# Retention block on eight cores: order of the first loads, rotary tables per tile, and the group norm's root on GpSimd

### What does this kernel compute?

```python
def hybrid_layer(x, ...):                      # x: (8, 4096, 1024) float32
    h = rmsnorm(x, ln_mix)
    z = h @ w_in                               # q | k | v | g | pool channels u | gate logits
    qh = rotary(q) * 128 ** -0.5; kh = rotary(k)
    ret = retention_chunkwise(qh, kh, v)       # 4 heads, key 128, value 256, chunks of 128
    mu = mean(ret, -1); var = mean(square(ret - mu), -1)
    ret_n = (ret - mu) * rsqrt(var + 1e-6) * gn_gain
    y_ret = (silu(g) * ret_n) @ w_ret_up
    y_pool = multiscale_pool(u, pool_w, pool_scale) @ w_pool_up   # windows 2, 4, 8, 16
    gates = sigmoid(gate_logits + b_gate)
    x = x + (gates[..., :D] * y_ret + gates[..., D:] * y_pool) @ w_o
    h2 = rmsnorm(x, ln_mlp)
    return x + square(relu(h2 @ w_up)) @ w_down
out = rmsnorm(hybrid_layer(x, ...), ln_final)
```

### Which lines change?

- Loads at the start: GpSimd issues weight chunk 0 only when block 0 of x has landed, and the other chunks only when block 3 has. SyncE issues blocks 4 to 7 of x when block 3 has landed, and the last two gain rows when chunk 3 has.
- Rotary tables: the host lays cosine and sine out per tile, as 128 rows of 1024 floats, and one DMA brings both; before, two DMAs gathered runs of 64 floats.
- Group norm: VectorE stops at mean and variance. GpSimd adds epsilon, raises to the power -0.5, negates the mean and multiplies it by the root (`group_rstd`). VectorE's integer seed with two Newton steps is gone.
- GpSimd's order: `pooling` is cut into its four groups, and the eight `group_rstd` of a tile stand between them and the weight loads.

```diff
@@ -288,8 +287,7 @@
             def load_angles(s):
                 if s > 0:
                     sp.wait_ge(*free("k", s - 1, 7))
-                sp.dma_start(out=cst[:, 0], in_=cos_d[s * TT:(s + 1) * TT, :].rearrange("(c p) f -> p c f", p=128)).then_inc(l_cos, 16)
-                sp.dma_start(out=cst[:, 1], in_=sin_d[s * TT:(s + 1) * TT, :].rearrange("(c p) f -> p c f", p=128)).then_inc(l_sin, 16)
+                sp.dma_start(out=cst[:].rearrange("p t b f -> p (t b f)"), in_=ang_d[s]).then_inc(l_ang, 16)
 
             def load_residual(s, half):
                 sp.wait_ge(*free("pool", s, half, 7))
...
@@ -313,9 +311,12 @@
             sp.dma_start(out=cf[:], in_=cf_d).then_inc(l_cf, 16)
             sp.dma_start(out=cbt[:], in_=cb_d).then_inc(l_cb, 16)
             for tb in range(NTB):
+                if tb == 4:
+                    sp.wait_ge(l_x0[3], 16)
                 sp.dma_start(out=xr[tb], in_=x_block(0, tb)).then_inc(l_x0[tb], 16)
             load_row(0)
             load_angles(0)
+            sp.wait_ge(l_ring[3], 16)
             load_row(1)
             load_row(2)
             for s in range(NT):
...
@@ -576,7 +577,7 @@
                 act.wait_ge(s_nmr, NTB * s + i + 1)
                 for h in range(H):
                     o_ = bank("o", s, i, h // 2)[:, (h % 2) * 256:(h % 2 + 1) * 256]
-                    ins = act.activation(out=o_, in_=o_, func=AF.Identity, scale=gy[:, h:h + 1], bias=nmr[:, h:h + 1])
+                    ins = act.activation(out=o_, in_=o_, func=AF.Identity, scale=rstd[:, h:h + 1], bias=nmr[:, h:h + 1])
                 ins.then_inc(s_idn, 1)
 
             def step(s, kind, i):
...
@@ -729,8 +730,7 @@
                     dve.wait_ge(s_rot, n - 1)
                 if j == 0 and tb == 0:
                     dve.wait_ge(s_sg, 16 * (s + 1))
-                    dve.wait_ge(l_cos, 16 * (s + 1))
-                    dve.wait_ge(l_sin, 16 * (s + 1))
+                    dve.wait_ge(l_ang, 16 * (s + 1))
                 dve.wait_ge(*full(*name))
                 dve.tensor_tensor(out=t1, in0=pv, in1=cosb, op=ALU.mult)
                 dve.tensor_tensor(out=t2[:, :, 0, :], in0=pv[:, :, 1, :], in1=sinb, op=ALU.mult)
...
@@ -749,18 +749,11 @@
                         dve.wait_ge(*full("o", s, i, h // 2))
                     ins = dve.bn_stats(out=bst[:, h, :], in_=bank("o", s, i, h // 2)[:, (h % 2) * 256:(h % 2 + 1) * 256])
                 chain(ins)
+                if NTB * s + i > 0:
+                    dve.wait_ge(s_nmr, NTB * s + i)
                 for h in range(H):
                     ins = dve.bn_aggr(out=mv[:, h, :], in_=bst[:, h, :])
-                chain(ins)
-                chain(dve.tensor_scalar(out=gv, in0=mv[:, :, 1], scalar1=EPS, scalar2=None, op0=ALU.add))
-                chain(dve.tensor_single_scalar(out=gt.bitcast(I32), in_=gv.bitcast(I32), scalar=1, op=ALU.arith_shift_right))
-                chain(dve.tensor_scalar(out=gy.bitcast(I32), in0=gt.bitcast(I32), scalar1=-1.0, scalar2=MAGIC, op0=ALU.mult, op1=ALU.add))
-                chain(dve.tensor_scalar(out=gh, in0=gv, scalar1=-0.5, scalar2=None, op0=ALU.mult))
-                for _ in range(2):
-                    chain(dve.tensor_tensor(out=gt, in0=gy, in1=gy, op=ALU.mult))
-                    chain(dve.scalar_tensor_tensor(out=gt, in0=gt, scalar=1.0, in1=gh, op0=ALU.mult, op1=ALU.mult))
-                    chain(dve.scalar_tensor_tensor(out=gy, in0=gt, scalar=1.5, in1=gy, op0=ALU.add, op1=ALU.mult))
-                dve.scalar_tensor_tensor(out=nmr, in0=mv[:, :, 0], scalar=-1.0, in1=gy, op0=ALU.mult, op1=ALU.mult).then_inc(s_nmr, 1)
+                ins.then_inc(s_agg, 1)
 
             def swish(s, i):
                 dve.wait_ge(s_idn, NTB * s + i + 1)
...
@@ -884,28 +878,41 @@
                 pool.tensor_tensor(out=dv[:, :, 0, :], in0=t1[:, :, 0, :], in1=t2[:, :, 0, :], op=ALU.subtract)
                 pool.tensor_tensor(out=dv[:, :, 1, :], in0=t1[:, :, 1, :], in1=t2[:, :, 1, :], op=ALU.add).then_inc(s_rot, 1)
 
-            def pooling(s, half):
-                for g in range(4):
...
-                pool.tensor_copy(out=uh[:, :, 0:16], in_=uh[:, :, 512:528]).then_inc(s_carry, 1)
+            def group_rstd(s, i):
+
+                n = NTB * s + i
+                if n > 0:
+                    pool.wait_ge(s_idn, n)
+                pool.wait_ge(s_agg, n + 1)
+                pool.tensor_scalar(out=gv, in0=mv[:, :, 1], scalar1=EPS, scalar2=None, op0=ALU.add).then_inc(s_rstd, 1)
+                pool.wait_ge(s_rstd, 3 * n + 1)
+                pool.tensor_tensor(out=rstd, in0=gv, in1=mhalf.broadcast_to([128, H]), op=ALU.pow).then_inc(s_rstd, 1)
+                pool.tensor_scalar(out=nmean, in0=mv[:, :, 0], scalar1=-1.0, scalar2=None, op0=ALU.mult).then_inc(s_rstd, 1)
+                pool.wait_ge(s_rstd, 3 * n + 3)
+                pool.tensor_tensor(out=nmr, in0=nmean, in1=rstd, op=ALU.mult).then_inc(s_nmr, 1)
+
+            def pooling(s, half, g):
+                src = uh[:, g, :]
+                dst_ = pbf[:, g, half * HT:(half + 1) * HT]
+                pool.wait_ge(*free("pu", s, 0, half, g))
...
+                ins.then_inc(s_pbf, 1)
+                pool.wait_ge(s_pbf, 8 * s + 4 * half + g + 1)
+                if g == 3:
+                    pool.tensor_copy(out=uh[:, :, 0:16], in_=uh[:, :, 512:528]).then_inc(s_carry, 1)
 
             def mix(s, half, cb):
                 m1 = scr[:, (cb % 2) * 1024:(cb % 2) * 1024 + 512]
...
@@ -923,21 +930,41 @@
                         pool.wait_ge(*full(*last_group(p - NRING)))
                     pool.dma_start(out=ring[p % NRING][:], in_=wall_d[p % NCH]).then_inc(l_ring[p % NRING], 16)
 
-            load(0, 0, 1, 2)
+            pool.wait_ge(l_x0[0], 16)
+            load(0, 0)
+            pool.wait_ge(l_x0[3], 16)
+            load(0, 1, 2, 3)
             pool.dma_start(out=pwb[:].rearrange("p g d -> p (g d)"), in_=pw_d).then_inc(l_pw, 16)
-            load(0, 3, 4)
+            load(0, 4)
             pool.wait_ge(l_cf, 16)
+            pool.wait_ge(s_init, 5)
             for s in range(NT):
                 load(s, 5, 6)
                 for j in range(2):
                     for tb in range(NTB):
                         rotary(s, j, tb)
                     load(s, 7 + 2 * j, 8 + 2 * j)
+                group_rstd(s, 0)
+                group_rstd(s, 1)
                 load(s, 11)
-                pooling(s, 0)
-                load(s, 13, 12)
-                pooling(s, 1)
-                load(s, 14, 15)
+                pooling(s, 0, 0)
+                group_rstd(s, 2)
+                pooling(s, 0, 1)
+                pooling(s, 0, 2)
+                group_rstd(s, 3)
+                pooling(s, 0, 3)
+                load(s, 13)
+                pooling(s, 1, 0)
+                group_rstd(s, 4)
+                pooling(s, 1, 1)
+                load(s, 12)
+                pooling(s, 1, 2)
+                group_rstd(s, 5)
+                pooling(s, 1, 3)
+                load(s, 14)
+                group_rstd(s, 6)
+                load(s, 15)
+                group_rstd(s, 7)
                 for half in range(2):
                     for cb in range(8):
                         mix(s, half, cb)
...
@@ -997,7 +1024,8 @@
         cb[:, 128 + h * 128:128 + (h + 1) * 128] = np.diag(gam[h] ** idx * DK ** -0.5)
         cb[:, 640 + h * 128:640 + (h + 1) * 128] = np.diag(gam[h] ** (-idx))
     cb = cb.astype(ml_dtypes.bfloat16)
-    return cosT, sinT, cb
+    ang = np.ascontiguousarray(np.stack([cosT, sinT]).reshape(2, NT, NTB, 128, 64).transpose(1, 3, 0, 2, 4)).reshape(NT, 128, 2 * NTB * 64)
+    return ang, cb
 
 
 def _prep(x, ln_mix, w_in, b_gate, gn_gain, w_ret_up, pool_w, pool_scale, w_pool_up, w_o, ln_mlp,
```

More of the change, by code:

```diff
@@ L27 @@
 GAM = [1.0 - 2.0 ** (-5.0 - h) for h in range(H)]
-MAGIC = 1597463007.0
 C_G, C_Q, C_V0, C_K, C_V1, C_GA0, C_PU, C_GA1, C_RET0, C_POOL, C_RET1, C_WO = 0, 2, 3, 4, 5, 6, 7, 8, 11, 12, 13, 14
@@ L153, in build_program @@
     wall_d = nc.dram_tensor("wall", [NCH, 128, 4096], F32, kind="ExternalInput").ap()
-    cos_d = nc.dram_tensor("cosT", [SEQ, 64], F32, kind="ExternalInput").ap()
-    sin_d = nc.dram_tensor("sinT", [SEQ, 64], F32, kind="ExternalInput").ap()
+    ang_d = nc.dram_tensor("ang", [NT, 128, 2 * NTB * 64], F32, kind="ExternalInput").ap()
     cf_d = nc.dram_tensor("cf", [128, 240], F32, kind="ExternalInput").ap()
@@ L204, in build_program @@
         l_res = [sem("l_res%d" % i) for i in range(NTB)]
-        l_cos, l_sin = sem("l_cos"), sem("l_sin")
+        l_ang = sem("l_ang")
         l_cf, l_cb, l_pw = sem("l_cf"), sem("l_cb"), sem("l_pw")
@@ L216, in build_program @@
         s_sbf = sem("s_sbf")
-        s_gn, s_nmr, s_idn = sem("s_gn"), sem("s_nmr"), sem("s_idn")
+        s_gn, s_agg, s_rstd, s_nmr, s_idn = sem("s_gn"), sem("s_agg"), sem("s_rstd"), sem("s_nmr"), sem("s_idn")
         s_pl, s_pbf, s_carry = sem("s_pl"), sem("s_pbf"), sem("s_carry")
@@ L249, in build_program @@
```

(30 more changed lines are left out.)

### What does the profiler show before the change?

How to read it: one execution, slowest core, us unless ns; L and a number is a source line. 1 busy time by engine, 2 the same in 40 slices (tenths; PEclk the granted TensorE clock), 3 DMA queues, 4 the chain that set the end, 5 groups by cost and what they waited for, 6 DMA issues and landing times.

```text
span 1956.9 us, 29298 instructions; the slowest of 8 cores (1955.5 to 1956.9 us)
## 1 busy us (share of the span) xinstructions
PE 1893.6 (97%) x9760; PEld 908.4 (46%) x9760; DVE 966.5 (49%) x1908; ACT 714.7 (37%) x1277; POOL 539.5 (28%) x613
## 2 busy tenths in 40 slices
PE   2999999999999999999999999999999999999998
PEld 1445444444445544444444554444444454444443
DVE  2447653343635856134464675523465477543225
ACT  1456514123345543312244661422224466141112
POOL 0135432112022732311103454122101445321220
PEclk9999999999999999999999999999999999999999
DMA  9444565355646356446384445654557244553532
GB/s 192 99 64 80 106 147 91 57 107 95 135 81 105 58 113 142 75 82 121 61 183 67 77 70 126 130 86 75 104 105 148 44 78 74 123 100 58 87 65 86
DMA packets 41583, 190.64 MB, mean 97 GB/s; under 512 B 12000, under 2 KB 12256, under 8 KB 25056
## 3 DMA queue, kind: packets, MB, share of 16 engines
q0 software_dynamic: 18576, 134.36, 42.1%
q1 hardware_dynamic: 22864, 54.43, 8.8%
HBM read 306.34 MB, written 16.78 MB: 165 GB/s over the span
## 4 chain that ended last, share of the span: by engine, by line
PE 94%; DMA 2%; DVE 1%; issue 1%; ACT 1%; SPq 0%; DVEq 0%; ACTq 0%
PE ps L349 88%; DMA gx<-x 2%; PE ps L355 2%; PE ps L411 1%; PE ps L412 1%; PE ps L424 1%; ACT ps L579 1%; PE ps L399 0%; PE ps L391 0%; PE ps L382 0%; DVE xn L697 0%; DVE stat L750 0%; ACT Sbf L573 0%; SPq L316 0%; ACT gx L634 0%
## 5 line engine op out<-in xcount | busy, mean ns | idle before, releaser
L349 PE MATMUL ps<-ring,hT 128*128 128x512 bf16 x2048 | 461.1, 382 | 0.0
L349 PE MATMUL ps<-ring,mem 128*128 128x512 bf16 x2048 | 447.4, 379 | 0.0
L349 PE MATMUL ps<-sgh,ring 128*128 128x512 bf16 x2048 | 445.3, 379 | 0.0
L717 DVE TENSOR_TENSOR gx<-ps,gx 128x512 f32<-128x512 f32 x320 | 220.0, 689 | 219.5 <-PE ps L349 219.3
L653 ACT ACTIVATE scr<-ps 128x512 f32<-128x512 f32 x256 | 152.9, 597 | 461.4 <-PE ps L349 461.4
L349 PEld LDWEIGHTS ps<-sgh,ring 128*128 128x128 bf16 x2048 | 199.8, 98 | 238.1
L349 PEld LDWEIGHTS ps<-ring,mem 128*128 128x128 bf16 x2048 | 199.5, 98 | 236.7
L349 PE MATMUL ps<-hT,ring 128*128 128x512 bf16 x1280 | 302.4, 379 | 4.3 <-ACT gx L634 4.3
L349 PEld LDWEIGHTS ps<-ring,hT 128*128 128x128 bf16 x2048 | 198.6, 98 | 225.5 <-issue 5.0
L924 POOL DMA_DIRECT2D ring<-wall x128 | 71.1, 556 | 800.8 <-PE ps L349 768.6
L853 DVE TENSOR_TENSOR mem<-scr 128x512 bf16<-128x512 f32 x128 | 88.6, 692 | 350.5 <-ACT scr L653 350.5
(11 more groups left out here) (82 smaller groups left out, 1626.7 us busy)
## 6 DMA issues: line engine op xcount, KB each, us to landing
ring<-wall POOLq DMA_DIRECT2D x128, 1024.0 KB, 10.7
gx<-x SPq DMA_DIRECT2D x40, 512.0 KB, 8.5
out<-gx SPq DMA_DIRECT2D x32, 512.0 KB, 3.1
vzx<-x SPq DMA_DIRECT2D x24, 512.0 KB, 5.8
rows<-rows SPq DMA_DIRECT2D x3, 512.0 KB, 9.1
cst<-cosT SPq DMA_DIRECT2D x4, 256.0 KB, 3.7
cst<-sinT SPq DMA_DIRECT2D x4, 256.0 KB, 4.9
cbs<-cb SPq DMA_DIRECT2D x1, 288.0 KB, 3.6
```

The costliest lines, as they stand in the source:

```text
L349: ins = pe.matmul(out, lhsT=lhsT, rhs=rhs, start=i == 0, stop=i == len(pairs) - 1)
L717: dve.tensor_tensor(out=x_, in0=bank(*name)[:], in1=x_, op=ALU.add).then_inc(free(*name)[0], 1)
```

### How long did it take before?

| | before |
|---|---|
| time, median of 3 (lowest, highest) | 1959.16 us (1959.1, 2063.04) |
| time of the profiled execution | 1958.6 us |
| span of its slowest core | 1956.9 us |
| PE busy | 1893.6 us (97%) |
| DVE busy | 966.5 us (49%) |
| ACT busy | 714.7 us (37%) |
| POOL busy | 539.5 us (28%) |
| DMA queue of GpSimd (weights) | 134.36 MB, 42.1% of 16 engines |
| DMA queue of SyncE (x, tables, rows, stores) | 54.43 MB, 8.8% of 16 engines |
| PE's share of the chain that ended last | 94% |

### Did it help?

The edit hardly moved the run time (-0.26%).

The changed kernel took 1954.18 us (median), the kernel before beside it 1959.26 us. The ratio is 0.9974, with a 95% interval of 0.9966 to 0.9982: faster by about 5 us, about a fifth of the 23 us that were forecast. In some executions, whatever the kernel, four or all of the eight cores run at a lower granted clock and take longer, which the medians count in and the ratios leave out.

What follows compares the result with a forecast made beforehand. TensorE was taken to bound the kernel, 1893.6 us busy of 1956.9. From 1959.2 us, 20 for the start and 3 for the norm were subtracted, giving 1936 us, 8 in 10 between 1926 and 1948.

Steps and rivals of the forecast that it cites:

- 20 us from the start: First tile's start: TensorE streams from about 45 instead of 57.35, 12 us, plus four groups of 1.9 us already done.
- 3 from the norm: Group norm: shortening the chain on GpSimd saves 3 us of the 6.3 us that TensorE waits behind it.
- x waits for the weight chunks, 8 us a block: Start: all loads share the DMA engines, so blocks of x land about 8 us apart while weights run.
- 42 was forecast for the last: Start: block 3 near 16 us, three blocks at 8 us each, the last soon after, near 42.
- seven groups done: Start: when TensorE streams from about 45 us, seven row groups are done instead of three, four of 1.9 us each.
- 2 for 3.2: Group norm: the chain on GpSimd takes about 2 us, where ScalarE followed VectorE's chain 3.2 us after its start.
- slack, since a statistic comes every 12.6 us: GpSimd's order: pooling and weight loads between the norm steps can wait, as a statistic comes every 12.6 us.
- the way to end slower: GpSimd's order: late norm steps hold output banks, 1 us for each of 32 chunks; about 1991 us with x no earlier.
- 3 us of TensorE's 6.3 us wait for Sbf: Retention: TensorE waits behind the norm chain 6.3 us in all, 1.6 once a tile; 3 us counted as saved.

### Why was the prediction wrong?

The forecast was 1936 us (1926 to 1948), 20 us from the start and 3 from the norm; it came to 1954.18 against 1959.26. The direction was right, and both terms failed in size, the second also in sign. Below, a tile is one of the four parts of 1024 tokens and a block one of its eight parts of 128; the retention stage runs from a tile's gates to its second norm.

**The main cause.** The start gave at most half of what was forecast, and the norm on GpSimd, in the order it was given, cost time instead of saving it. In the profiled executions, slowest core against slowest core, the start gave 9.9 us where 20 were forecast (by the moment at which all eight blocks are done with the first weight chunk), and the four retention stages took 5.1 us more (548.2 for 543.0) where 3 were to be saved: 10 and 8 us, together the 18 by which the forecast missed. Each part was also run alone. With the first loads and tables alone the kernel took 1952.0 us, 7.3 less than before; with the norm and GpSimd's order alone it took 1967.2 (lowest 1964.9), 6 to 8 more. These two don't add up to the measured 5 us to the microsecond, but they agree in the signs.

**The start: x against the weights.** The prediction saw that x waits for the weight chunks, 8 us a block, and that only blocks 0 to 3 are freed of it. This was right: block 3 was there at 13.7 us, and blocks 4 to 7 at 26.5, 34.4, 42.4 and 46.1 where 42 was forecast for the last. With chunks 2 to 4 held until block 7 was there, it came at 32.7, and the kernel took 1943.5 us, 10.7 less than the whole change. That edit changes nothing but when these weight loads, and those behind them, are issued, so it was they that x waited for. The Trainium skill, "DMA: Bandwidth & Descriptors", section "Queues, rings and completion order", says that a DMA engine takes turns between the queues that have work, a packet at a time; by that rule x on one queue gets its turn however many chunks wait on the other, and the trace agrees in that a block of 512 KB took 8 us beside 1024 KB chunks and as little as 1.5 to 2.5 us without them.

**The start: the groups that were to be done already.** The step that failed most was "seven groups done" when the stream begins, worth four groups of 1.9 us. Four were done, against three before, and the stream began at 49.7, not 45. Three missing groups are 5.7 us, and the later landing of block 7 (46.1, not 42) is 4: together the 10 us that the start fell short. The program's own order showed it: TensorE transposes block b + 3 before group b, so groups 1 to 3 wait for blocks 4 to 6, and group 4 needs a bank of four that ScalarE empties only behind all eight norms. But a group done early is not worth its 1.9 us, either. With the transposes moved and two banks emptied earlier, five groups were done before block 7, and the mark at which all eight are done stood at 57.20 us instead of 57.34 (medians over the cores 56.5 and 57.4). The group behind TensorE's 5 us wait for block 6 ran at half clock, in 3.57 us instead of 1.89, where in the whole change everything behind block 7 ran at full clock; that takes back 1.7 us. A table load of 1.28 us on ScalarE, which this edit brings with it, takes back up to 1.3 more. So the landing of the last blocks counted most; what the early groups are worth without that table load was not tried.

**The norm: the length of the chain came out right.** Behind the statistics, four operations on GpSimd bring ScalarE to its work in 2.2 us where VectorE's eleven took 3.0, with the power taking 1.04 us of it. The forecast said 2 for 3.2. The number was in part luck: it was made up of three steps of 0.22 us with 0.2 to 0.4 between, and a power of five times that length was not in it.

**The norm: "slack, since a statistic comes every 12.6 us" was wrong.** The spacing of the statistics says how often the step runs, not how late it may come. For block 5 of the first tile the statistics were ready at 193.0 us, and GpSimd, still in a pooling group, began at 199.3; ScalarE idled 2.9 us, and with its other evictions behind the norm TensorE stood 2.3 us, where the kernel before has 0.9. On the two slowest cores the clock then fell; the stretch rows of the changed kernel there (from:to and length in us; for PE, PEld, DVE, ACT and POOL busy time and count; granted clock, DMA share, GB/s) show it:

```profile
197.00:203.00 6.00, 4.79 (x30) 2.35 (x27) 0.75 (x2) 2.77 (x6) 5.13 (x8) 1.00 0.43 83
203.00:206.00 3.00, 1.93 (x7) 0.83 (x8) 1.89 (x3) 3.00 (x6) 2.71 (x3) 0.82 0.00 0
206.00:209.00 3.00, 3.00 (x14) 1.65 (x13) 1.15 (x4) 1.48 (x4) 2.58 (x4) 0.61 0.00 0
```

This fall, to 1.2 from 2.4 GHz, is the difference between 139.9 us for the stage on these two cores and 138.2 on the other six; before it was 135.8. With the step of block 5 moved ahead of that pooling group the 2.3 us wait was gone and the stage took 136.6 us on the three cores where the clock held. On the other five it fell behind the next long wait, 2.4 us for Sbf (the bf16 copy of the retention state), which had been 1.6 us: there GpSimd came 4.2 us late to block 6's statistics. So the kernel came down to 1952.4 us only, 1.8 less.

**The norm: a weight load in front of block 7.** The prediction named a norm step behind a blocked weight load or a long pooling step as the way to end slower, at 1 us for each of 32, and left it out of the sum because of that slack. It was there, in part: block 5's step in the first tile, as told, and block 7's in all four. In every tile block 7's step stood behind the load of chunk 15, which waits for TensorE's last gate group, and began 1.6 us after its statistics. With that step ahead of the load, too, the kernel took 1946.6 us, 5.8 less than with block 5 moved alone, and TensorE's waits behind ScalarE for pbf (the pooled channels, 4.1 us in four) and behind VectorE for scr (the gated products, 1.4 in four) were gone. That is 5.4 us less than with the start alone and VectorE's norm, so the 3 us that the forecast gave the norm were there to be had, and more: it was the place of the steps that lost them. From the second tile on this stage took 134.5 to 134.9 us, against 136.0 to 136.3 in the whole change and 135.8 before.

**The wait that was read as the norm's.** The prediction counted 3 us of TensorE's 6.3 us wait for Sbf as the norm's. This wait is 6.3 us before and after, with the chain shortened: the traces show ScalarE busy without a gap there, first with the norm (1.9 us), then with the state copy (1.07 us). In the first tile the norm's factors were ready 2.6 us before ScalarE came to them in the kernel before, and 3.6 us in the changed one. It is ScalarE's queue, not the root. The waits in which the chain does end last are the small ones for pbf and scr, 1.5 and 1.4 us in all before, which the forecast left out.

**What stays open.** The start alone led by 9.0 us at the first mark (core 0 against core 0) and by 7.5 at the end: about 1.0 went in the second and third tiles and 0.6 at the end, and why was not tried. The norm alone cost 6 to 8 us in the time and 6.3 in the four stages, more than the 2.2 us by which the whole change stands above the start alone. The small losses of the start alone are part of that gap, and so is block 7's wait in the third tile, 1.7 us with the norm alone and 1.0 in the whole change; why it is longer there is open. Holding the weights back and moving the two norm steps were not run together.

### What carries over to other kernels?

When work moves to an engine that runs in order, its new place is worth more than its length: look for what stands in front of it and for when its reader is free, and put it ahead of any load that waits for another engine (here 0.8 us of shorter chain turned into 0.7 us of longer one, until it was moved). Moving one late step can make the next one the latest, so look at the block behind it, too. At a start where weights and inputs share the DMA engines, follow the last input block that the stream needs, not the first, and hold back every chunk that is not wanted before it. Work done ahead of that last block counted little here: TensorE idled again, and its next group ran at half clock.

### What did the runs show of the hardware?

- GpSimd's power of 128 x 4 float32 takes 1.04 us, where its additions and multiplications of the same size take 0.20 to 0.24.
- A wait of 2.3 us by TensorE in a busy stretch was followed by a granted clock of 0.82 and 0.61 over the next 6 us on two cores, and by none on the other six of the same execution; it made the stage 1.65 us longer there. A 2.4 us wait did so on five of eight cores when block 5's step was early, and a 2.6 us wait on all eight when the weights were held back. A 1.7 us wait in the third tile did so on four of eight with the norm alone. In the kernel before, whose longest wait in this stage was 1.6 us, no core fell. Since the slowest core sets the time, one such core is enough: in the ten executions of the changed kernel without the lower clock the spans of the cores lay 1.0 to 4.5 us apart, and in the profiled one of before 1.4.
